# One stationary block for both softmax maps in the weighted sums of the running streams

**Trace summary.** The page is one execution under the profiler, slowest core; times in us unless marked ns, Lnnn a source line. Parts: engine busy times, 40 slices in busy tenths (PEclk is TensorE's granted clock), DMA queues, the critical chain, the costliest instruction groups (busy, mean ns, idle before and its releaser), DMA issues.

```text
span 2070.3 us, 37913 instructions; the slowest of 8 cores (2043.8 to 2070.3 us)
## 1 busy us (share of the span) xinstructions
PE 1869.8 (90%) x14808; PEld 1105.3 (53%) x14808; DVE 771.2 (37%) x1556; ACT 472.5 (23%) x744; POOL 191.2 (9%) x246
## 2 busy tenths in 40 slices
PE   2789999999997875898799999999999999999995
PEld 1455767767754543777455454444545454544442
DVE  2352344344345365123311423325150514334158
ACT  2363444444444442002300000000000000000004
POOL 1112121121111000100000000000000000000000
PEclk9889999999999996999799999999999999999998
DMA  9865866477386225980463452643543544625204
GB/s 195 172 192 61 94 72 72 58 77 77 49 82 61 29 31 182 173 106 1 82 82 45 78 80 44 82 72 52 82 66 57 82 56 68 82 48 75 42 1 183
DMA packets 265252, 167.74 MB, mean 81 GB/s; under 512 B 125537, under 2 KB 253985, under 8 KB 260200
## 3 DMA queue, kind: packets, MB, share of 16 engines
q0 software_dynamic: 240144, 114.06, 44.5%
q1 hardware_dynamic: 24936, 51.26, 7.5%
HBM read 257.89 MB, written 21.45 MB: 135 GB/s over the span
## 4 chain that ended last, share of the span: by engine, by line
PE 79%; DVE 7%; DMA 5%; issue 4%; ACT 3%; DVEq 0%; POOL 0%; SPq 0%; another core or an unknown queue 0%; ACTq 0%; POOLq 0%
PE score L829 17%; PE score L832 17%; PE bank L848 16%; PE bank L595 5%; PE bank L799 3%; PE bank L608 3%; PE score L799 3%; PE bank L723 3%; DMA xs<-xin 2%; PE bank L579 2%; PE bank L502 2%; PE score L681 2%; PE bank L750 2%; PE score L502 2%; DMA wo<-w_out 1%
## 5 line engine op out<-in xcount | busy, mean ns | idle before, releaser
L829 PE MATMUL score<-n2T,wgu 128*128 128x512 bf16 (+1 forms) x2112 | 367.5, 327 | 1.5 <-DVE n2T L1315 1.3
L832 PE MATMUL score<-n2T,wgu 128*128 128x512 bf16 (+1 forms) x2112 | 364.7, 326 | 0.0
L848 PE MATMUL bank<-wd,actT 128*128 128x512 bf16 x1584 | 344.3, 379 | 11.0 <-DVE hres L1369 7.3
L1345 DVE TENSOR_TENSOR actT<-score,sgt 128x512 bf16<-128x512 f32 x132 | 73.7, 558 | 622.0 <-ACT sgt L1028 622.0
L1369 DVE TENSOR_TENSOR hres<-bank,hres 128x512 f32<-128x512 f32 x396 | 271.8, 691 | 69.1 <-PE bank L848 68.6
L829 PEld LDWEIGHTS score<-n2T,wgu 128*128 128x128 bf16 x2112 | 178.9, 98 | 176.1 <-issue 5.7
L1028 ACT ACTIVATE sgt<-score 128x512 f32<-128x512 f32 x132 | 64.7, 490 | 902.9 <-PE score L832 902.9
L832 PEld LDWEIGHTS score<-n2T,wgu 128*128 128x128 bf16 x2112 | 179.0, 98 | 166.0
L848 PEld LDWEIGHTS bank<-wd,actT 128*128 128x128 bf16 x1584 | 153.8, 98 | 198.2 <-issue 14.7
L945 ACT ACTIVATE pt<-score,cols 128x1024 bf16<-128x1024 f32 x128 | 141.6, 1112 | 208.9 <-PE score L681 102.0
L723 PE MATMUL bank<-kv,pt 128*128 128x129 bf16 x1024 | 80.1, 221 | 27.2 <-ACT pt L945 13.0
(11 more groups left out here) (255 smaller groups left out, 1705.4 us busy)
## 6 DMA issues: line engine op xcount, KB each, us to landing
wgu<-w_gate POOLq DMA_DIRECT2D x22, 1024.0 KB, 9.5
wgu<-w_up POOLq DMA_DIRECT2D x22, 1024.0 KB, 13.7
wd<-w_down POOLq DMA_DIRECT2D x11, 2048.0 KB, 13.0
xs<-xin SPq DMA_DIRECT2D x17, 1024.0 KB, 8.3
w<-w_in POOLq DMA_DIRECT2D x26, 512.0 KB, 8.1
y<-hres SPq DMA_DIRECT2D x9, 1024.0 KB, 3.9
ktm<-ck POOLq DMA_DIRECT2D x16, 512.0 KB, 6.5
vc<-cv POOLq DMA_DIRECT2D x16, 512.0 KB, 8.6
```

Of the source, the lines that this page charges most:

```text
L829: mm = pe.matmul(bkf(bA)[:, 0:n], lhsT=wgu[pair % 2][:, c, 0, sub * 128:(sub + 1) * 128], rhs=n2T[:, c, c0:c0 + n], start=(c == 0), stop=( ...
L832: mm = pe.matmul(bkf(bB)[:, 0:n], lhsT=wgu[pair % 2][:, c, 1, sub * 128:(sub + 1) * 128], rhs=n2T[:, c, c0:c0 + n], start=(c == 0), stop=( ...
L848: mm = pe.matmul(bkf(b), lhsT=actT[g % 2][:, i, tt * 128:(tt + 1) * 128], rhs=wd[g % 2][:, i, cb * 512:(cb + 1) * 512], start=(i == 0), st ...
L1345: dve.tensor_tensor(out=actT[g % 2][:, i, c0:c0 + n], in0=bkf(b)[:, 0:n], in1=sgt[k[0] % 2][:, 0:n], op=ALU.mult).then_inc(free[b], 1)
```

**Starting point.**

- median of 3 runs: 2070.93 us (2068.68 to 2071.71)
- span of the profiled execution, slowest core (core 5): 2070.3 us
- spans of the other cores: 2043.8 to 2064.8 us
- busy, share of the span: TensorE 90%, VectorE 37%, ScalarE 23%, GpSimd 9%
- weighted sums of the streams with the cache, line 750: 512 products, 38.6 us busy
- first and last of them: 262.0 and 812.1 us
- stretch 430 to 500 us (a middle head): TensorE busy 66.5 of 70 us, granted clock 1.00
- stretch 640 to 710 us (a late head): TensorE busy 58.6 of 70 us, granted clock 1.00
- stretch 785 to 822 us (end of attention): TensorE busy 16.3 of 37 us, granted clock 0.61

**Computes.**

```python
DEC_BATCH, DEC_SEQ, PAST_LEN, N_META = 16, 64, 2048, 16
DIFF_HEADS, QK_DIM, V_DIM = 8, 128, 128      # a map uses 64 of the 128

def _diff_attention(q, k, v, bias, mask, lam, g_subln, lambda_init):
    logits = (jnp.einsum('bqhmd,bkhmd->bhmqk', q, k2).astype(jnp.float32) * ATT_SCALE
              + bias[None, :, None].astype(jnp.float32))
    logits = jnp.where(mask, logits, NEG_INF)
    a = jax.nn.softmax(logits, axis=-1)
    wts = a[:, :, 0] - lam * a[:, :, 1]
    o = jnp.einsum('bhqk,bkhe->bqhe', wts.astype(v.dtype), v)
    o = _rmsnorm(o, g_subln, SUBLN_EPS) * (1.0 - lambda_init)

k_all = jnp.concatenate([cache_k[l].astype(k_s.dtype), k_s], axis=1)
v_all = jnp.concatenate([cache_v[l].astype(v_s.dtype), v_s], axis=1)
b_s = _diff_attention(q_s, k_all, v_all, bias, mask, lam, g_subln[l], lambda_init)
```

**Change tried.** The two maps of a stream stand side by side in `pt`: for each block of 128 keys 64 columns of map 0 and then 64 of map 1. One product over 128 stationary columns takes the place of two over 64. Stream s accumulates in bank 4+s, with map 0 in partitions 0 to 63 and map 1 in 64 to 127. ScalarE writes the exponentials in that order. A new function on VectorE, `samples_difference`, takes both banks out, moves map 1 across the partitions, and joins the streams again in the layout that the later steps read.

```diff
--- before.py
+++ after.py
@@ -332,6 +332,8 @@
     vc = [sb(f"vc{i}", [128, 17, 130], BF16) for i in range(2)]
     ob = sb("ob", [128, 9, 128], BF16)
     wbuf = sb("wdiff", [128, 9, 128], F32)
+    w1s = sb("w1s", [64, 2, 128], F32)
+    dvs = sb("dvs", [128, 2], F32)
     wp = sb("wp", [128, 4, 2, 256], BF16)
     pst = [sb(f"pst{i}", [16, 384], F32) for i in range(2)]
 
@@ -739,26 +741,23 @@
                 pv_done[n] = (full[5], use[("O", h, 2 * p + 1)][1])
             elif u[0] == "s":
                 s, i = u[1], u[2]
-                if s == 0 and i == 0:
-                    b, v = take(("O", h, 8), 4, (s_ow, 9 * h + 9))
+                if i == 0:
+                    b, v = take(("O", h, 8 + s), 4 + s, (s_ow, 9 * h + 9))
                     wait_all(v)
                 if i == 0:
                     pe.wait_ge(d_v[s], 32 * (h + 1))
                 for c in range(8):
-                    for m in range(2):
-                        c0 = 512 * m + 64 * c
-                        mm = pe.matmul(bkf(4)[64 * s:64 * s + 64, 129 * m:129 * m + 129], lhsT=pt[:, c0:c0 + 64], rhs=vc[s][:, 8 * i + c, 0:129], start=(i == 0 and c == 0 and m == 0), stop=False, skip_group_check=True)
+                    mm = pe.matmul(bkf(4 + s)[:, 0:129], lhsT=pt[:, 128 * c:128 * c + 128], rhs=vc[s][:, 8 * i + c, 0:129], start=(i == 0 and c == 0), stop=False, skip_group_check=True)
                 mm.then_inc(s_pv, 1)
                 pv_count[0] += 1
                 pv_done[n] = (s_pv, pv_count[0])
             else:
+
                 for s in range(2):
-                    for m in range(2):
-                        pe.matmul(bkf(4)[64 * s:64 * s + 64, 129 * m:129 * m + 129], lhsT=pt[0:16, 512 * m + 64 * s:512 * m + 64 * s + 64], rhs=vc[s][0:16, 16, 0:129], start=False, stop=False, skip_group_check=True)
-                    for m in range(2):
-                        mm = pe.matmul(bkf(4)[64 * s:64 * s + 64, 129 * m:129 * m + 129], lhsT=pt[64 * s:64 * s + 64, 512 * m + 128:512 * m + 192], rhs=v_[64 * s:64 * s + 64, 17, 0:129], start=False, stop=(m == 1), skip_group_check=True)
-                mm.then_inc(full[4], 1)
-                pv_done[n] = (full[4], use[("O", h, 8)][1])
+                    pe.matmul(bkf(4 + s)[:, 0:129], lhsT=pt[0:16, 128 * s:128 * s + 128], rhs=vc[s][0:16, 16, 0:129], start=False, stop=False, skip_group_check=True)
+                for s in range(2):
+                    pe.matmul(bkf(4 + s)[:, 0:129], lhsT=pt[64 * s:64 * s + 64, 256:384], rhs=v_[64 * s:64 * s + 64, 17, 0:129], start=False, stop=True, skip_group_check=True).then_inc(full[4 + s], 1)
+                pv_done[n] = (full[5], use[("O", h, 9)][1])
 
         pv_count = [0]
         for h in range(-1, 8):
@@ -941,14 +940,20 @@
             if u[0] == "p" and u[2] == 0:
                 act.activation(out=pt[:, :, 0:256], in_=area[:, :, 0:256], func=AF.Exp, bias=fb, scale=ATT_SCALE).then_inc(s_pt, 1)
                 act.activation(out=pt[:, :, 256:512], in_=area[:, :, 256:512], func=AF.Exp, bias=far, scale=ATT_SCALE).then_inc(s_pt, 1)
-            elif u[0] in "ps":
+            elif u[0] == "s":
+
+                blocks = PT[n % 4][:].rearrange("p (c m x) -> p m c x", m=2, x=64)
+                act.activation(out=blocks, in_=area.rearrange("p m (c x) -> p m c x", x=64), func=AF.Exp, bias=far, scale=ATT_SCALE).then_inc(s_pt, 1)
+            elif u[0] == "p":
                 act.activation(out=pt[:, :, :], in_=area, func=AF.Exp, bias=far, scale=ATT_SCALE).then_inc(s_pt, 1)
             elif u[0] == "l":
                 act.activation(out=pt[:, :, 0:256], in_=area[:, :, 0:256], func=AF.Exp, bias=far, scale=ATT_SCALE).then_inc(s_pt, 1)
                 act.activation(out=pt[0:16, :, 256:512], in_=area[0:16, :, 256:512], func=AF.Exp, bias=far[0:16], scale=ATT_SCALE).then_inc(s_pt, 1)
             else:
-                act.activation(out=pt[0:16, :, 0:128], in_=area[0:16, :, 0:128], func=AF.Exp, bias=far[0:16], scale=ATT_SCALE).then_inc(s_pt, 1)
-                act.activation(out=pt[:, :, 128:192], in_=area[:, :, 128:192], func=AF.Exp, bias=far, scale=ATT_SCALE).then_inc(s_pt, 1)
+                ends = PT[n % 4][0:16, 0:256].rearrange("p (s m x) -> p m s x", m=2, x=64)
+                own = PT[n % 4][:, 256:384].rearrange("p (m x) -> p m x", m=2)
+                act.activation(out=ends, in_=area[0:16, :, 0:128].rearrange("p m (s x) -> p m s x", x=64), func=AF.Exp, bias=far[0:16], scale=ATT_SCALE).then_inc(s_pt, 1)
+                act.activation(out=own, in_=area[:, :, 128:192], func=AF.Exp, bias=far, scale=ATT_SCALE).then_inc(s_pt, 1)
 
         def block_out(j, t):
             u = ubuf[j % 3]
@@ -1189,6 +1194,28 @@
             dve.scalar_tensor_tensor(out=sqj[:], in0=wbuf[:, t, :], scalar=dv[:, 0:1], in1=wbuf[:, t, :], op0=ALU.mult, op1=ALU.mult, accum_out=s_[:, 0, t:t + 1]).then_inc(s_ssq, 1)
             dve.wait_ge(s_ssq, 9 * h + t + 1)
 
+        def samples_difference(h):
+
+            s_ = sm[:, h % 2, :, :]
+            o = []
+            for s in range(2):
+                b, nf = use[("O", h, 8 + s)]
+                dve.wait_ge(full[b], nf)
+                o.append(bkf(b))
+                inst = dve.reciprocal(out=dvs[:, s:s + 1], in_=o[s][:, 128:129])
+            mark(inst)
+            for s in range(2):
+                inst = dve.tensor_scalar(out=w1s[0:64, s, :], in0=o[s][64:128, 0:128], scalar1=dvs[64:128, s:s + 1], scalar2=cols[64:128, C_NEGLAM:C_NEGLAM + 1], op0=ALU.mult, op1=ALU.mult)
+            if h:
+                dve.wait_ge(s_ob, h)
+            mark(inst)
+            for s in range(2):
+                inst = dve.scalar_tensor_tensor(out=wbuf[64 * s:64 * s + 64, 8, :], in0=o[s][0:64, 0:128], scalar=dvs[0:64, s:s + 1], in1=w1s[0:64, s, :], op0=ALU.mult, op1=ALU.add)
+            inst.then_inc(s_ow, 1)
+            dve.wait_ge(s_ow, 9 * h + 9)
+            dve.scalar_tensor_tensor(out=sqj[:], in0=wbuf[:, 8, :], scalar=rc[:, h % 2, 8, 0:1], in1=wbuf[:, 8, :], op0=ALU.mult, op1=ALU.mult, accum_out=s_[:, 0, 8:9]).then_inc(s_ssq, 1)
+            dve.wait_ge(s_ssq, 9 * h + 9)
+
         def state_out(j):
             b, nf = use[("us", j)]
             dve.wait_ge(full[b], nf)
@@ -1266,6 +1293,7 @@
 
 
         dve.memset(values_of(3)[:, :, 128:129], 1.0)
+        mark(dve.memset(rc[:, :, 8, :], 1.0))
         for h in range(-1, 8):
             for lab in ORDER[h]:
                 kind = lab[0]
@@ -1277,7 +1305,7 @@
                         difference(lab[1], 2 * u[1])
                         difference(lab[1], 2 * u[1] + 1)
                     elif u[0] == "n":
-                        difference(lab[1], 8)
+                        samples_difference(lab[1])
                 elif kind == "rs":
                     variance(lab[1])
                 elif kind == "ob":
```

**Effect.** Change in run time: -0.42%.

| | before | after |
|---|---|---|
| median | 2070.93 us | 2061.72 us |
| ratio, 95% interval | 1 | 0.9958 (0.9944 to 0.9972) |
| span of the profiled execution, slowest core | 2070.3 us (core 5) | 2062.4 us (core 0) |
| products of the sample units (the `s` units of the streams), that core | 512, 38.6 us busy | 256, 22.6 us busy |

The change makes the kernel faster: 0.0042 x 2070.93 = 8.7 us, by the interval 5.8 to 11.6 us. The forecast was 17 us. Medians are over all runs; the ratio leaves out runs in which the cores of a die ran slower.

The account below looks back on a forecast made before the run. TensorE was taken to set the time in the streams' weighted sums, fully in heads 0 to 4, partly in heads 5 to 7. Terms -12.5 - 5 + 0.7 gave about -17 us: 2054 us, range 2049 to 2062.

Parts of the forecast that it names:

- The pace: TensorE's sample units: product time follows the 129 moved columns, hardly the stationary width; eight products take about 0.55 us.
- Heads 0 to 4: Streams' weighted sums there: TensorE is the limit, so the whole saving of about 2.5 us a head counts, 12.5 us.
- Heads 5 to 7: Streams' weighted sums there: TensorE also waits on pooling work and exponentials, so about two thirds count, 5 us.
- The closing step of the last head: VectorE's longer step after the last head: the transposes wait for it, so 0.7 us comes off the gain.
- The strongest way to a slower kernel: Exponential with rearranged output takes about 1 us more in all 40 units, TensorE waiting: about 2090 us; slower 0.03.
- a later release of the accumulators: Other route to about 2090 us: both accumulators released later, about 1 us more per unit in 40 units; slower 0.03.

**Why the direction was right and the size was not.**

The main cause of the gain is the TensorE time of the streams' weighted sums. With everything of the change kept but the two maps' products done one after the other again in 64-column blocks, the kernel took 1.0001 of the time before (0.9975 to 1.0027), against 0.9958 (0.9944 to 0.9972) with the change. With the same 64-column products in alternation, so that the two maps' products ran at the same time, it took 0.9958 (0.9942 to 0.9975). Heads 1 to 4 lasted 295.9 us before, 295.6 with the maps one after the other, 290.8 in alternation and 289.7 with the change.

The pace was forecast right. A product's time was taken from the 129 moved columns and not from the width of the stationary block: a sample unit, the sums over 1024 cached keys of a stream, was expected at 0.55 us instead of 1.04, and it takes 0.56.

What failed is the step from TensorE's work to the span, in two terms.

- *Heads 0 to 4, where the whole 2.5 us a head were counted, 12.5 us.* That was about 0.5 us for each of four sample units and as much for the closing unit, the sums over the last cached and the new keys. Heads 1 to 4 gained 6.2 us together, 1.55 each; with head 0 the stage gained 9.4, of which head 0's 3.2 rest in part on luck: its shortest core gained 2.2, and its cores differ by more. The reasoning was that TensorE followed from row to row with no idle, so that whatever it saves shortens the head. Over a whole head that was not so: before the change too it waited some 4 us a head for ScalarE and VectorE, at other places. And a row without idle tells only that the other engines were in time, not by how much. The closing unit's scores pass through VectorE's additions and two exponentials on ScalarE, and the products that were shortened had covered that chain. Now TensorE waits 0.63 us for the exponentials, and stands about 0.45 us ahead of the next head's first scores. That is about 1 us of the 2.5. From start to start, the stretch from the fourth sample unit to the next head's first scores lasted 2.13 us before and lasts 2.20, so the saving of the fourth unit and of the closing unit is lost whole. The other three units gave 0.48 us each, and the projection ahead of each of the four became 0.1 us shorter, a gain that the sum did not have. With one block of projection moved behind the last scores and the next head's semaphore waits moved ahead of the closing sums, both stops are gone and heads 1 to 4 take 287.8 us: 1.9 us of the lost 3.8 come back, and a wait of 0.62 us a head for ScalarE at the start of the next head is new.
- *Heads 5 to 7, where two thirds were counted, 5 us.* They gained 2.5 us, and nearly all in head 5 (2.0). Heads 6 and 7 went from 173.2 to 172.6 us, less than their cores differ by. TensorE was busy for 130.4 us of them before and for 130.0 after, so the shorter products hardly shortened its work. Its granted clock lay lower there: the time at the lower of its two levels, 1.2 instead of 2.4 GHz, was 17.1 us in head 6 and 33.1 in head 7, against 6.0 and 26.9 before, and at that level eight products that last 0.62 us last 1.07. I held that for the cause of the missing gain, and it is at most a small part of it. With 106 products that nobody reads added in TensorE's idle time, the low-level time fell by 21.8 us in the two heads together, and the heads became 0.7 us shorter; in head 6 one wait for VectorE grew from 0.6 to 2.5 us instead (core 2). The page "TensorE: Matmul & The Clock Gate" of the Trainium skill says in Part 1 that activity releases the throttle; the 50.2 us at the low level against 28.4 with the added products agree.

What is left open is where the saving of heads 6 and 7 went. With the maps' products one after the other in these two heads alone, they took 2.5 us more than with the change, for 3.1 us more of TensorE's work; with that in all heads they took 1.6 us more. So the products are at least partly on the path there. But those two runs, 175.1 and 174.2 us, are also 1.9 and 1.0 us above the kernel before, with products that are no slower than its own: something else of the change seems to cost 1 to 2 us in these heads (an estimate from single profiles), of which the clock explains 0.7 at the most that was measured. VectorE's longer step and ScalarE's order of writes were not undone by themselves. Why the clock in head 6 went lower is open too: with the work given back in all heads the low-level time there was 6.7 us, but with the work given back in these two heads alone it was still 14.4 of 17.1.

The closing step of the last head was forecast at 0.7 us more; the stage from there to the output projection became 0.6 us longer, and VectorE's step itself 0.5 us (1.42 to 1.93). The strongest way to a slower kernel, an exponential slowed by its rearranged output, did not happen: with 1024 values a partition it takes 1.11 us either way. Nor did a later release of the accumulators: ahead of the sample units TensorE waited 0.5 us for VectorE in the whole profile, before and after.

The sum then reads: 9.4 us from heads 0 to 4, 2.5 from heads 5 to 7, 0.6 back at the end, 11.3 us in attention, where 17 were forecast. The profiled execution shows 8.9 over all stages, since those that hold the same instructions took 2.4 us more; they vary by more than that between cores.

**What to carry to other kernels.**

When a saving on a busy engine is to be counted in full, look first for what the saved time covered: at each place where the next product needs another engine's result, the slack between that result and its use is the limit of the saving. Here 1 us of 2.5 a head went there, at the closing unit and the scores behind it. And a kernel that writes narrow products need not widen them: here it was nearly enough that neighbours in the program write different halves of the partitions (290.8 us for heads 1 to 4, against 289.7 with the wide products).

**What the runs showed of the hardware.**

Sixteen products with 64 stationary columns took 1.04 us when all wrote the same half of the partitions (in the layout before the change), 0.85 us when eight wrote the lower half and then eight the upper, and 0.59 us when they alternated. Eight with 128 columns took 0.56 us. The page "TensorE: Matmul & The Clock Gate" of the Trainium skill says in Part 3 that small products run concurrently when they are given different tiles of the array, and that the column of the tile follows from where the output starts in PSUM; the 0.59 us agree. So putting back 64-column products in alternation did not put back the old time.

Sixteen projection products ahead of a sample unit lasted 1.00 us from start to start when the unit's stationary blocks had 64 columns, in either order, and 0.90 when they had 128.

A lower granted clock need not cost time: 21.8 us less of it in two heads, where TensorE stood idle for 42 of 173 us, were worth 0.7 us.
